# Five modulation totals move from the weight stream to three stage borders

## The chip, the cores and the metric

One core of one Trainium2 chip runs the whole program in one launch. The metric is the device time of that core in microseconds.

## The reference

Two two-layer transformers run one after the other on a sequence of 256 tokens of width 1024, in float32. The first has four stages: a hybrid mixer, a feed-forward (ffn 0), a dilated attention, and a feed-forward (ffn 1). Each stage n is wrapped in a modulation that comes from one condition vector `c` and a 1024x3072 matrix per stage:

```python
def modulation(c, w, b):
    return jnp.split(jax.nn.silu(c) @ w + b, 3, axis=-1)

def sandwich(x, mod, g_pre, g_post, fn):
    shift, scale, gate = mod
    h = rms_norm(x, g_pre) * (1.0 + scale[:, None]) + shift[:, None]
    return x + gate[:, None] * rms_norm(fn(h), g_post)
```

The second transformer (a mixer of attention and state space, a mixture of experts, an mLSTM, a mixture of experts) has no modulation; the change doesn't touch it.

## The kernel before

**The stream.** All weights come as 504 pieces of 128x1024 (512 KB) in one fixed order. Pieces 0 to 27 belong to the hybrid mixer, 28 to 93 to ffn 0, 94 to 133 to attention, 134 to 199 to ffn 1. SyncE (its queue is SP) issues every load, in order, into four slots. ScalarE rounds a piece to its high part (`hi_to`, line 1502, tile WH), VectorE subtracts it from the piece for the low part (`lo_to`, line 2025, tile WL), and TensorE multiplies with both. ScalarE and VectorE work ahead of TensorE by up to `LOOK = 3` pieces; they do so inside their waits (`filled`). Nothing but this order sets when a piece is made.

**The modulation.** There are 12 parts (`ADA_PARTS`: a stage and 0 for shift, 1 for scale, 2 for gate). Part p has eight steps, one for each 128 rows of its matrix: VectorE multiplies the loaded 128x1024 slice by a column of silu(c) and adds it to an accumulator (`ada_step`, lines 2018 and 2022). `ada_plan` puts the steps behind given pieces, so VectorE makes a step right after the low part of that piece. The loads are spread over SP's queue by `ada_places`; a load into a slot waits until the step that read the slot before is done, and later parts (from step 80) have only two slots (tile AD).

**The total.** The accumulator still has to be summed over the 128 partitions. `ada_total` does this on TensorE in `piece()`, just ahead of the piece that the plan names. For parts 0 and 1 of a stage it is eight matmuls with a 128x128 slice of the accumulator as weights and one column as the moving operand. TensorE makes each float32 matmul in two passes, so these are 16 instructions. Parts 2 (gates) take two matmuls of 512 columns. Then VectorE adds the bias (`ada_end`), and for a scale also `(1 + scale) * gain`. All parts but part 1 share the accumulator ACC, so a part has to be totalled before the next one begins.

**A border.** Between stages the sums of squares have to go round: the last matmuls of a stage, squares on ScalarE, the residual on VectorE, squares again, a diagonal matrix for each half of the tokens (`diag`, on VectorE), turns of the activations through TensorE with that diagonal (line 654, `PSA<-T,XT`), scale and shift on ScalarE (`keep_features`, line 1491), and the split into high and low parts on VectorE (`split_features`, tile XHL). The first matmuls of the next stage wait for that split. While VectorE makes the diagonals, TensorE runs fillers, which are matmuls of 256 columns whose result nobody reads (`busy`, `PSA<-CT` or `PSB<-CT`). A filler is two instructions. Borders 1, 2 and 3 stand ahead of ffn 0, attention and ffn 1. `post` on VectorE makes the low part of the next stage's first piece (at border 2 also that of the second), and `pre` makes that of the second:

```python
            def pre(n):
                for m in range(2):
                    y = negated_root(st_pre, m, 8 * n + 2 + 2 * m)
                    V.wait()
                    V(ts(diag[:, m, :], ident, y, -1.0, ALU.mult, ALU.mult), s_diag)
                lo_to(ends[n - 1] + 1)
                split_features(n)
```

Attention uses the second half of the tile GHF for its output; ffn 1 uses none of it.

Of the kernel before, what the change touches and what calls it, by code (L numbers as in the profile page):

```python
# [7 lines left out]
ALU = mybir.AluOpType  # L8
# [6 lines left out]
P = 128  # L15
# [121 lines left out]
PLAN, FIRST = weight_plan()  # L137
# [19 lines left out]
STAGES = list(FIRST)  # L157
ADA_PARTS = [(0, 1), (0, 0), (1, 1), (0, 2), (1, 0), (2, 1), (2, 0), (1, 2), (3, 1), (3, 0), (2, 2), (3, 2)]
ROWS_LOADED = 12


ADA_BEHIND_LEVELS = (32, 33, 34, 35)
# [2 lines left out]
def ada_plan():  # L165


    step, total, end = {}, {}, {}
    at = 1
    for p in range(2, 12):  # L170
        n, part = ADA_PARTS[p]
        if p == 5:
            at = FIRST["ffn", 0] + 6
        if p == 10:
            at = FIRST["att"] + 2
        pieces = {3: (12, 12, 13, 13, 16, 17, 17, 18), 4: (22, 22, 22, 22, 23, 24, 25, 26),
                  9: (82, 83, 84, 85, 86, 87, 88, 88)}.get(p, range(at, at + 8))
        for k in range(8):
            if 8 * p + k not in ADA_BEHIND_LEVELS:
                step.setdefault(pieces[k], []).append(8 * p + k)  # L180
        last = pieces[7]
        if part == 2 and p != 3:
            last = max(last, FIRST[STAGES[n]] + ROWS_LOADED + 8)
        total[last + 1] = p
        if p != 3:
            end[last + (2 if p == 4 else 3 if p < 4 else 4)] = p
        at = last + (4 if p < 5 else 5)
    return step, total, end
# [174 lines left out]
def build(nc, a, out):  # L363
    ctx = ExitStack()
    with ctx:
# [57 lines left out]
        gring = Ring(4, [sig(f"s_bank{i}_filled").sem for i in (4, 5)], [sig(f"s_bank{i}_free").sem for i in (4, 5)])  # L423

        def ada_ring(p):
            return pring if p < 2 else gring if p == 3 else ring

        def par(name, a0=0, n=None, p=P):
            at, w = PO[name]
            n = w - a0 if n is None else n  # L430
            return PR[0:p, at + a0:at + a0 + n]
# [17 lines left out]
        def bank(b, lo=0, hi=512, p=P, p0=0):  # L449
            t = PSA if b < 4 else PSB  # L450
            o = (b % 4) * 512
            return t[p0:p0 + p, o + lo:o + hi]

        def quarter(t, b):

            return t[:, 512 * b:512 * b + 512]
# [33 lines left out]
        GLB, at = {}, 0  # L490
# [23 lines left out]
        ada_at += [AR[:, x:x + 1024] for x in range(1024, 5120, 1024)]  # L514
        ada_at += [AR[:, x:x + 1024] for x in range(7168, 13312, 1024)]
        ada_at += [AR[:, x:x + 1024] for x in (0, 5376)]
        accs = (ACC[:, :], AR[:, 1024:2048])

        tmp_at = {1: 15104, 3: 0}
        tmps = {j: [v3(AR[:, x + 512 * i:x + 512 * i + 512], 2) for i in range(2)] for j, x in tmp_at.items()}  # L520
# [129 lines left out]
        def _(e):  # L650
            taken = [0]

            def mm(o, l, r, start, stop, skip=False):
                return e.matmul(o, l, r, start=start, stop=stop, skip_group_check=skip)  # L654
# [6 lines left out]
            def use(tag, k=1, of=ring, fill=None, free=None):  # L661
                u = of.take(tag, taken[0] - 1, k, fill, free)
                for sem, n in u.before:
                    e.wait_ge(sem, n)
                return u

            def busy(count, b=None):


                prior = ring.prior[ring.i]  # L670
                if prior and b is None:
                    e.wait_ge(*prior)
                for _ in range(count):
                    mm(bank(ring.base + ring.i if b is None else b, 0, 256), ident, CT[:, 0:256], True, True)

            def ada_total(p):
                n, part = ADA_PARTS[p]
                acc = accs[p == 1]
                u = use(("ada", p), 2 if part == 2 else 1, of=ada_ring(p))
                e.wait_ge(s_adastep.sem, ada_count(8 * p + 7))  # L680
                if part == 2:
                    for half in range(2):
                        t = mm(bank(u.b + half), onesd, acc[:, half * 512:half * 512 + 512], True, True)
                else:
                    for f in range(8):
                        t = mm(bank(u.b, f, f + 1), acc[:, f * P:(f + 1) * P], onesd[:, 0:1], True, True)
                t.then_inc(u.fill[0], 1)

            def piece():
                n = taken[0]  # L690
# [139 lines left out]
            def pre(n):  # L830
                if n == 0:
                    into_features(STAGES[n], XT, (diag[:, 0, :], diag[:, 1, :]), [(s_diag.sem, 2)] * 2, 2)
                    return
                busy(17 if n == 1 else 13, 4 if n == 3 else None)
                into_features_by_tiles(n, diag, [(s_diag.sem, 2 * n + m + 1) for m in range(2)], 0)

            def wait_sums_read(stage):
# [85 lines left out]
                       x == ADA_BY_PE[0] and f == 0, False, skip=True)  # L923
            e.wait_ge(s_adastep.sem, ada_count(15))
            for f in range(8):
                t = mm(bank(shifts.b, f, f + 1), accs[1][:, f * P:(f + 1) * P], onesd[:, 0:1], False, f == 7, skip=True)
            t.then_inc(shifts.fill[0], 1)


# [555 lines left out]
        def _(e):  # L1485
# [28 lines left out]
            def square(out, src, sum_, bias=0.0):  # L1514

                A(act(out, src, ACTF.Square, bias=bias, scale=1.0 / 32.0, accum=sum_), s_sq)
# [7 lines left out]
            def pre(n):  # L1524
                for b in range(4):
                    if n:
                        e.wait_ge(s_xn.sem, 4 * (n - 1) + b + 1)
                    square((quarter(junk, 1) if b == 3 else bank(5 + b)) if n == 3 else bank(4 + b) if n else quarter(junk, b), quarter(XT, b), st_pre[:, b:b + 1])
                shift, sc = MC[:, n * 24:n * 24 + 8], MC[:, n * 24 + 8:n * 24 + 16]
                if n == 0:  # L1530
                    hi_to(0)
                e.wait_ge(*(ring if n else pring).uses["ada", ADA_PARTS.index((n, 0))].free)
                for j in range(8):
                    if n == 0 and j == 4:
                        hi_to(1)
                    keep_features(n, j, sc[:, j:j + 1], shift[:, j:j + 1])
# [474 lines left out]
        def _(e):  # L2011
# [4 lines left out]
            def ts(o, i, s1, s2, op0, op1=None):  # L2016
                if op1 is None:
                    return e.tensor_scalar(o, i, s1, None, op0)
                return e.tensor_scalar(o, i, s1, s2, op0, op1)
# [4 lines left out]
            def tt(o, i, j, op):  # L2024
                return e.tensor_tensor(o, i, j, op)  # L2025
# [7 lines left out]
            def lo_to(n):  # L2033
                while low[0] <= min(n, KNOWN[known[0]]):
                    m = low[0]
                    low[0] += 1
                    e.wait_ge(s_hi.sem, m + 1)
                    V(tt(lo_slot(m), raw_slot(m), hi_slot(m).bitcast(F32), ALU.subtract), s_lo)
                    for x in ADA_STEP.get(m, ()):
                        ada_step(x)  # L2040
                    if m in ADA_END:
                        ada_end(ADA_END[m])
                    for g in meanwhile:
                        next(g, None)
# [11 lines left out]
            def ada_step(x):  # L2056
                p, k = divmod(x, 8)
                i = ADA_PLACE[x]
                acc, w = accs[p == 1], ada_at[i]
                e.wait_ge(s_ada[i].sem, 16 * ADA_COUNT[x])  # L2060
                if k == 0:
                    V(ts(acc, w, csil_d[:, 0:1], None, ALU.mult), s_adastep)
                else:
                    e.wait_ge(s_adastep.sem, ada_count(x) - 1)
                    V(stt(acc, w, csil_d[:, k:k + 1], acc, ALU.mult, ALU.add), s_adastep)

            def ada_end(p):
                n, part = ADA_PARTS[p]
                u = ada_ring(p).uses["ada", p]
                if p == 4:  # L2070
                    e.wait_ge(*u.fill)
                else:
                    filled(u)
                if part == 2:
                    e.wait_ge(s_gate.sem, 48 * (n + 1))
                    V.wait()
                    ps, o = (PSA if u.b < 4 else PSB), u.b % 4 * 512
                    V.frees(tt(RS[:, :], ps[:, o:o + 1024], RS[:, :], ALU.add), u)
                    V.wait()
                    for half in range(2):  # L2080
                        V(tt(quarter(RS, half), quarter(RS, half), post_row[half], ALU.mult))
                    return
                m = MC[:, n * 24 + part * 8:n * 24 + part * 8 + 8]
                V.frees(tt(m, bank(u.b, 0, 8), par("adab", n * 24 + part * 8, 8), ALU.add), u)
                if part == 1:
                    V.wait()
                    V(stt(m, m, 1.0, par("npre", n * 8, 8), ALU.add, ALU.mult))
# [72 lines left out]
            def pre(n):  # L2160
                for m in range(2):
                    y = negated_root(st_pre, m, 8 * n + 2 + 2 * m)
                    V.wait()
                    V(ts(diag[:, m, :], ident, y, -1.0, ALU.mult, ALU.mult), s_diag)
                lo_to(ends[n - 1] + 1)
                split_features(n)

# [1067 lines left out]
```

## Time and profile before

| | us |
|---|---|
| median of 3 runs | 1470.08 (1467.49 to 1472.61) |
| profiled execution, its own time | 1477.99 |
| its span, first to last instruction | 1476.2 |
| TensorE matmul busy | 1419.5 (96%) |
| VectorE busy | 1141.5 (77%) |
| ScalarE busy | 819.6 (56%) |
| mean granted TensorE clock | 0.980 of 2.4 GHz |

The profile is of one execution. Busy times are sums of its instructions. Matmuls overlap, so a matmul's listed duration is longer than its place in the stream; the place is the distance from one start to the next. In a row of the timeline the brackets give the idle time of the engine ahead of the instruction and what ended it.

### The profile page before, as it was taken

The page shows a single profiled execution, that of the slowest core. Times are in us where ns is not written, and L with a number is a line of the kernel's source. Part 1 is how long each engine was busy: PE and PEld are TensorE (multiplying, and loading weights), DVE is VectorE, ACT ScalarE, POOL GpSimd, SP SyncE. Part 2 cuts the span into 40 slices and gives each one's busy share as a digit, 9 for nine tenths or more (in the row PEclk, how much of TensorE's full clock was granted, in tenths as well). Part 3 has the DMA queues.
Part 4 walks back from the last instruction along what each step waited for, and adds up shares of the span by engine and source line. Part 5 has one row for each costly group of instructions (what it writes and reads, how often), then busy time and mean ns, then how long its engine had stood idle before and what let it go on. Part 6 is the DMA issues. An engine that isn't in the chain of part 4 may idle for free.

```text
span 1476.2 us, 23563 instructions
## 1 busy us (share of the span) xinstructions
PE 1419.5 (96%) x9034; PEld 1256.0 (85%) x9034; DVE 1141.5 (77%) x1824; ACT 819.6 (56%) x1196; POOL 2.0 (0%) x6
## 2 busy tenths in 40 slices
PE   7989899999999999999999999999999999899997
PEld 7888788888898979999989878888879998788886
DVE  4898787887865657787467657799988966879997
ACT  1442444544544446455465446788766564678874
POOL 0000000000000000000000000000000000000000
PEclk7899999999999999999999999999999999999999
DMA  9982389987575524655635224899953544589992
GB/s 366 326 297 104 125 299 348 341 327 268 166 236 170 186 72 142 197 178 185 188 114 172 87 97 165 299 391 375 377 179 115 160 127 157 181 318 391 373 364 84
DMA packets 184515, 333.80 MB, mean 226 GB/s; under 512 B 13372, under 2 KB 127828, under 8 KB 184404
## 3 DMA queue, kind: packets, MB, share of 16 engines
q1 hardware_dynamic: 184404, 332.31, 64.6%
q8 instruction: 72, 1.18, 0.3%
q14 instruction: 39, 0.32, 0.1%
HBM read 331.18 MB, written 1.09 MB: 225 GB/s over the span
## 4 chain that ended last, share of the span: by engine, by line
PE 77%; DVE 12%; DMA 5%; ACT 3%; issue 3%; SPq 0%; DVEq 0%; ACTq 0%
PE PSA L654 16%; PE PSA L657 13%; PE PSA L659 13%; PE PSA L658 13%; PE PSB L657 6%; PE PSB L658 6%; PE PSB L659 6%; PE PSB L654 4%; DVE WL L2025 2%; DVE ACC L2022 2%; DMA AD<-ada_w 2%; DMA WR<-ffn_w_in 1%; ACT WH L1502 1%; DVE T L2025 1%; DMA WR<-hyb_w_in 1%
## 5 line engine op out<-in xcount | busy, mean ns | idle before, releaser
L2025 DVE TENSOR_TENSOR WL<-WR,WH 128x1024 fp32r<-128x1024 f32 x352 | 422.3, 1219 | 108.4 <-ACT WH L1502 107.5
L1502 ACT CAST WH<-WR 128x1024 fp32r<-128x1024 f32 x352 | 357.3, 1048 | 114.0 <-DMA WR<-hyb_w_in 45.5
L657 PE MATMUL PSA<-XHL,WH 128*128 128x256 f32 x976 | 284.1, 291 | 7.8 <-ACT T L1491 2.2
L658 PE MATMUL PSA<-XHL,WH 128*128 128x256 f32 x976 | 278.0, 285 | 0.0
L659 PE MATMUL PSA<-XHL,WL 128*128 128x256 f32 x976 | 277.8, 285 | 0.0
L657 PEld LDWEIGHTS PSA<-XHL,WH 128*128 128x128 f32 x976 | 188.9, 194 | 13.5 <-issue 5.4
L658 PEld LDWEIGHTS PSA<-XHL,WH 128*128 128x128 f32 x976 | 189.1, 194 | 0.9 <-issue 0.5
L2025 DVE TENSOR_TENSOR WL<-AR,WH 128x1024 fp32r<-128x1024 f32 x152 | 178.3, 1218 | 14.1 <-ACT WH L1502 14.1
L659 PEld LDWEIGHTS PSA<-XHL,WL 128*128 128x128 f32 x976 | 188.9, 194 | 0.0
L657 PE MATMUL PSB<-WH,GH 128*128 128x512 f32 x400 | 158.8, 397 | 2.1 <-DVE GL L2025 2.1
L658 PE MATMUL PSB<-WL,GH 128*128 128x512 f32 x400 | 156.6, 392 | 0.0
L659 PE MATMUL PSB<-WH,GL 128*128 128x512 f32 x400 | 156.5, 391 | 0.0
L1502 ACT CAST WH<-AR 128x1024 fp32r<-128x1024 f32 x152 | 151.5, 1049 | 4.0 <-PE PSA L659 4.0
L654 PE MATMUL PSA<-XHL,WH 128*128 128x512 f32 x336 | 118.8, 397 | 2.1 <-ACT T L1491 1.7
L657 PE MATMUL PSA<-WH,XHL 128*128 128x256 f32 (+1 forms) x352 | 116.2, 330 | 3.9 <-DVE AR L2022 2.7
L659 PE MATMUL PSA<-WH,XHL 128*128 128x256 f32 (+1 forms) x352 | 113.5, 322 | 0.0
L658 PE MATMUL PSA<-WL,XHL 128*128 128x256 f32 (+1 forms) x352 | 113.3, 322 | 0.0
L654 PE MATMUL PSA<-XHL,WL 128*128 128x256 f32 x336 | 94.3, 281 | 0.0
L657 PEld LDWEIGHTS PSB<-WH,GH 128*128 128x128 f32 x400 | 75.6, 189 | 19.5 <-issue 4.4
L659 PEld LDWEIGHTS PSB<-WH,GL 128*128 128x128 f32 x400 | 75.5, 189 | 16.2
L658 PEld LDWEIGHTS PSB<-WL,GH 128*128 128x128 f32 x400 | 75.5, 189 | 15.3 <-issue 0.5
L1491 ACT ACTIVATE AR<-PSA 128x256 f32<-128x256 f32 (+1 forms) x71 | 31.2, 442 | 102.3 <-PE PSA L659 102.2
(290 smaller groups left out, 2354.3 us busy)
## 6 DMA issues: line engine op xcount, KB each, us to landing
AR<-moe_w_gate_up SPq DMA_DIRECT2D x96, 512.0 KB, 6.0
WR<-ffn_w_in SPq DMA_DIRECT2D x88, 512.0 KB, 4.7
WR<-moe_w_gate_up SPq DMA_DIRECT2D x64, 512.0 KB, 5.6
AR<-ada_w SPq DMA_DIRECT2D x59, 512.0 KB, 9.1
AR<-moe_w_down SPq DMA_DIRECT2D x56, 512.0 KB, 6.5
WR<-ffn_w_out SPq DMA_DIRECT2D x44, 512.0 KB, 4.3
WR<-att_w_qkv SPq DMA_DIRECT2D x36, 512.0 KB, 4.9
AD<-ada_w SPq DMA_DIRECT2D x34, 512.0 KB, 6.1
```

Source lines behind the costliest of these rows:

```text
L654: return e.matmul(o, l, r, start=start, stop=stop, skip_group_check=skip)
L657: e.matmul(o, lh, rh, start=start, stop=False, skip_group_check=True)
L658: e.matmul(o, lh, rl, start=False, stop=False, skip_group_check=True)
L659: return e.matmul(o, ll, rh, start=False, stop=stop, skip_group_check=True)
L1491: return e.activation(o, i, f, bias=bias, scale=scale)
L1502: A(e.copy(hi_slot(m), raw_slot(m)), s_hi)
L2022: return e.scalar_tensor_tensor(out=o, in0=i, scalar=s, in1=j, op0=op0, op1=op1)
L2025: return e.tensor_tensor(o, i, j, op)
```

## The change

The totals of parts 4 (shift of ffn 0), 5 and 6 (scale and shift of attention), 8 and 9 (scale and shift of ffn 1) are no longer made in `piece()`. They are made at borders 1, 2 and 3, where fillers stood, and VectorE makes their `ada_end` there, behind the second diagonal. Parts 5, 6, 8, 10 and 11 get accumulators of their own that stay in use until then: halves of GHF and GLF and a stretch of AR. Part 11 shares a half of GHF with part 10 and with attention's output, so its steps move from behind pieces 119 to 126 to behind 134 to 141; the eight loads move from pieces 113 to 124 of SP's queue to 128 to 139. Parts 8 and 9 go to one bank (4), in columns 0 to 7 and 8 to 15; the fillers of border 3 use bank 5, and ScalarE's squares there move to banks 6 and 7 and to a scratch tile.

```diff
+ADA_AT_BORDER = {1: (4,), 2: (5, 6), 3: (8, 9)}
...
+        if p == 11:
+            at = FIRST["ffn", 1]
...
-        total[last + 1] = p
-        if p != 3:
+        at_border = any(p in ps for ps in ADA_AT_BORDER.values())
+        if not at_border:
+            total[last + 1] = p
+        if p != 3 and not at_border:
             end[last + (2 if p == 4 else 3 if p < 4 else 4)] = p
...
-            return pring if p < 2 else gring if p == 3 else ring
+            return pring if p < 2 else gring if p in (3, 8) else ring
...
-        accs = (ACC[:, :], AR[:, 1024:2048])
+        gh_half, gl_half = GHF[:, 1024:2048], GLF[:, 1024:2048]
+        acc_of = {p: ACC[:, :] for p in range(12)}
+        acc_of.update({1: AR[:, 1024:2048], 5: gh_half, 6: AR[:, 13312:14336], 8: gl_half, 10: gh_half, 11: gh_half})
...
-            def ada_total(p):
+            def ada_total(p, at=0):
...
                     for f in range(8):
-                        t = mm(bank(u.b, f, f + 1), acc[:, f * P:(f + 1) * P], onesd[:, 0:1], True, True)
-                t.then_inc(u.fill[0], 1)
+                        t = mm(bank(u.b, at + f, at + f + 1), acc[:, f * P:(f + 1) * P], onesd[:, 0:1], True, True)
+                if p != 8:
+                    t.then_inc(u.fill[0], 1)
...
-                busy(17 if n == 1 else 13, 4 if n == 3 else None)
+                if n == 1:
+                    ada_total(4)
+                    busy(13)
+                if n == 2:
+                    ada_total(5)
+                    busy(2)
+                    ada_total(6)
+                    busy(4)
+                if n == 3:
+                    ada_total(8)
+                    ada_total(9, 8)
+                    busy(6, 5)
                 into_features_by_tiles(n, diag, [(s_diag.sem, 2 * n + m + 1) for m in range(2)], 0)
...
-                    square((quarter(junk, 1) if b == 3 else bank(5 + b)) if n == 3 else bank(4 + b) if n else quarter(junk, b), quarter(XT, b), st_pre[:, b:b + 1])
+                    out = quarter(junk, b) if n == 0 else quarter(junk, b - 2) if n == 3 and b > 1 else bank((6 if n == 3 else 4) + b)
+                    square(out, quarter(XT, b), st_pre[:, b:b + 1])
...
-                e.wait_ge(*(ring if n else pring).uses["ada", ADA_PARTS.index((n, 0))].free)
+                shifts = pring.uses["ada", 1] if n == 0 else gring.uses["ada", 8] if n == 3 else ring.uses["ada", 2 * n + 2]
+                e.wait_ge(*shifts.free)
...
                     V(ts(diag[:, m, :], ident, y, -1.0, ALU.mult, ALU.mult), s_diag)
+                for p in ADA_AT_BORDER[n]:
+                    ada_end(p)
                 lo_to(ends[n - 1] + 1)
                 split_features(n)
```

## Rows read from the trace of the kernel before

**Rows 1.** Page, part 4: chain that ended last, share of the span by engine
```profile
PE 77%; DVE 12%; DMA 5%; ACT 3%; issue 3%; SPq 0%; DVEq 0%; ACTq 0%
```

**Rows 2.** Busy by stretch: length, PE, PEld, DVE, ACT, POOL, clock, DMA share, GB/s
```profile
180.00:376.00 196.00, 194.29 (x1054) 166.30 (x1055) 161.62 (x184) 94.53 (x119) 0.00 (x0) 1.00 0.87 310
386.00:554.00 168.00, 160.15 (x1237) 148.25 (x1237) 109.72 (x144) 73.22 (x114) 0.00 (x0) 1.00 0.55 173
564.00:590.00 26.00, 25.42 (x203) 24.66 (x202) 16.79 (x28) 16.88 (x24) 0.00 (x0) 1.00 0.63 196
```

**Rows 3.** Waits of TensorE in ffn 0 (180 to 376 us)
```profile
PE PSA L654 <- DVE WL L2025: 0.4, 1, 0.4
```

**Rows 4.** Timeline of TensorE: start, duration, instruction; a run at 15, a total at 221
```profile
15.21 4.64 PE L654 MATMUL PSB<-SM,AR 128*128 128x1 f32 x32
...
221.24 1.84 PE L654 MATMUL PSA<-CT,ACC 128*128 128x1 f32 x16
...
223.26 0.40 PE L658 MATMUL PSB<-WL,GH 128*128 128x512 f32 x1
...
223.50 0.39 PE L659 MATMUL PSB<-WH,GL 128*128 128x512 f32 x1
```

**Rows 5.** Timeline of TensorE at borders 1, 2 and 3: fillers and turns
```profile
175.75 3.81 PE L654 MATMUL PSA<-T,XT 128*128 128x128 f32 x32
...
376.01 5.78 PE L654 MATMUL PSA<-CT 128*128 128x256 f32 x26
382.24 3.81 PE L654 MATMUL PSA<-T,XT 128*128 128x128 f32 x32 [0.45 <-DVE T L2019]
...
560.42 3.81 PE L654 MATMUL PSA<-T,XT 128*128 128x128 f32 x32 [0.44 <-DVE T L2019]
```

**Rows 6.** Timeline at border 3: low part, scale and shift, first of the split
```profile
561.85 1.22 DVE L2025 TENSOR_TENSOR WL<-WR,WH 128x1024 fp32r<-128x1024 f32 x1
...
562.98 3.76 ACT L1491 ACTIVATE T<-PSA,MC 128x256 f32<-128x256 f32 x8 [3.62 <-PE PSA L654]
...
563.58 0.29 DVE L2154 CAST XHL<-T 128x256 fp32r<-128x256 f32 x1 [0.51 <-ACT T L1491]
```

**Rows 7.** Timeline of VectorE: a correction ahead of border 1, border 2's split
```profile
164.23 0.17 DVE L2025 TENSOR_TENSOR MC<-PSA,PR 128x8 f32<-128x8 f32 x1 [4.99 <-PE PSA L654]
...
385.40 0.29 DVE L2154 CAST XHL<-T 128x256 fp32r<-128x256 f32 x1 [1.64 <-ACT T L1491]
```

**Rows 8.** Timeline of VectorE in attention: steps of part 11
```profile
470.28 0.75 DVE L2018 TENSOR_SCALAR ACC<-AD,SM 128x1024 f32<-128x1024 f32 x1
...
498.05 1.28 DVE L2022 SCALAR_TENSOR_TENSOR ACC<-AD,SM,ACC 128x1024 f32<-128x1024 f32 x1 [2.94 <-DMA AD<-ada_w]
```

**Rows 9.** Loads of ada_w in attention, 386 to 430 and 465 to 505
```profile
DMA to landing us min/median/max: 4.1/5.6/6.1
...
DMA to landing us min/median/max: 4.5/5.4/7.6
```

**Rows 10.** Timeline of VectorE at the start of ffn 1: low parts, first two products
```profile
568.14 3.49 DVE L2025 TENSOR_TENSOR WL<-WR,WH 128x1024 fp32r<-128x1024 f32 x3
...
577.06 0.69 DVE L2025 TENSOR_TENSOR AR<-AR,PSA 128x512 f32<-128x512 f32 x1 [0.30 <-PE PSA L659]
...
588.58 0.69 DVE L2025 TENSOR_TENSOR AR<-AR,PSA 128x512 f32<-128x512 f32 x1 [1.84 <-PE PSA L659]
```

**Rows 11.** Timeline of TensorE in attention: a gap of its stream
```profile
503.01 0.39 PE L657 MATMUL PSA<-XHL,WH 128*128 128x256 f32 x1 [0.67 <-DVE AR L2473]
```

**Rows 12.** Stretches around clock changes, columns as in rows 2
```profile
15.20:17.60 2.40, 2.40 (x24) 2.39 (x22) 2.12 (x11) 0.00 (x0) 0.00 (x0) 1.00 1.03 410
17.60:24.40 6.80, 6.80 (x34) 6.80 (x34) 5.91 (x6) 0.00 (x0) 0.00 (x0) 0.50 1.03 411
27.80:44.90 17.10, 14.88 (x69) 14.59 (x69) 9.86 (x29) 7.63 (x12) 0.00 (x0) 0.50 0.87 315
154.10:157.50 3.40, 3.40 (x9) 2.65 (x9) 3.15 (x4) 2.24 (x3) 0.00 (x0) 0.50 0.14 33
```

More of the change, by code:

```diff
@@ L674, in busy @@
                     mm(bank(ring.base + ring.i if b is None else b, 0, 256), ident, CT[:, 0:256], True, True)
-            def ada_total(p):
+            def ada_total(p, at=0):
                 n, part = ADA_PARTS[p]
-                acc = accs[p == 1]
-                u = use(("ada", p), 2 if part == 2 else 1, of=ada_ring(p))
+                acc = acc_of[p]
+                if at == 0:
+                    use(("ada", p), 2 if part == 2 else 1, of=ada_ring(p))
+                u = ada_ring(p).uses["ada", p] if at == 0 else gring.uses["ada", 8]
                 e.wait_ge(s_adastep.sem, ada_count(8 * p + 7))
@@ L925, in _ @@
             for f in range(8):
-                t = mm(bank(shifts.b, f, f + 1), accs[1][:, f * P:(f + 1) * P], onesd[:, 0:1], False, f == 7, skip=True)
+                t = mm(bank(shifts.b, f, f + 1), acc_of[1][:, f * P:(f + 1) * P], onesd[:, 0:1], False, f == 7, skip=True)
             t.then_inc(shifts.fill[0], 1)
@@ L2058, in ada_step @@
                 i = ADA_PLACE[x]
-                acc, w = accs[p == 1], ada_at[i]
+                acc, w = acc_of[p], ada_at[i]
                 e.wait_ge(s_ada[i].sem, 16 * ADA_COUNT[x])
@@ L2068, in ada_end @@
                 n, part = ADA_PARTS[p]
-                u = ada_ring(p).uses["ada", p]
-                if p == 4:
+                at = 8 if p == 9 else 0
+                u = gring.uses["ada", 8] if p == 9 else ada_ring(p).uses["ada", p]
+                if p in ADA_AT_BORDER.get(n, ()):
                     e.wait_ge(*u.fill)
@@ L2083, in ada_end @@
                 m = MC[:, n * 24 + part * 8:n * 24 + part * 8 + 8]
-                V.frees(tt(m, bank(u.b, 0, 8), par("adab", n * 24 + part * 8, 8), ALU.add), u)
+                t = tt(m, bank(u.b, at, at + 8), par("adab", n * 24 + part * 8, 8), ALU.add)
+                if p == 8:
+                    V(t)
+                else:
+                    V.frees(t, u)
                 if part == 1:
```

## The prediction

> **What bounds the kernel now.** I read the chain that ended last first: TensorE carries 77% of it and VectorE 12% [rows 1]. Then the stages. From the first border (168 us) into ffn 1 TensorE is busy nearly all the time at the full 2.4 GHz, while VectorE has 9 to 58 us of slack in each stretch shown [rows 2]. So a microsecond of TensorE work taken out of the stream there should be a microsecond off the end, unless VectorE or a transfer is late. In ffn 0, where four of the five totals stand, TensorE waited 0.4 us for a low part [rows 3]; nothing else of weight was late.
>
> **What one total costs in the stream.** A total of part 0 or 1 is eight single-column products, each in two passes: 16 instructions, 1.84 us in one row, with a stream instruction straight in front and behind [rows 4]. From its start (221.24) to the start of the second stream matmul behind it (223.26) are 2.02 us; the same pair without a total in front is one spacing of 0.24 apart (223.26 to 223.50). So a total costs 1.8 us of the stream. There are five such rows of 1.84 us: those of parts 5, 6, 8 and 9 are all inside ffn 0; that of part 4 lies 6 us ahead of border 1, in a stretch where TensorE also ran without a gap, up to the border's fillers. Removed: 5 x 1.8 = **-9.0 us**. The five corrections that VectorE made in the stream (0.17 us an operation [rows 7], and their waits) go too, off the path.
>
> **What the borders pay.** While VectorE turns sums of squares into diagonals, TensorE runs fillers: 26 instructions take 5.78 us [rows 5], 0.222 each, 0.444 for one filler of two passes.
> - Border 1: 17 fillers become a total and 13: 1.8 + 5.8 = 7.6 for 7.5 us. The turns at 175.75 followed the fillers with no wait [rows 5], so +0.1 us.
> - Border 2: 13 fillers become two totals and 6 fillers: 3.6 + 2.7 = 6.3 us for 5.8 us plus the 0.45 us that TensorE waited for the diagonal [rows 5]: +0.1 us.
> - Border 3: the same sum, against 5.8 + 0.44: +0.1 us, if it is on the path at all (below).
>
> VectorE now makes the corrections behind the second diagonal: one operation at border 1, three at borders 2 and 3 (add, scale, add, each waiting for the one before). At 0.17 us [rows 7] and some 0.03 between them these are 0.2, 0.6 and 0.6 us. At border 2 they sit in its 1.64 us of idle time before the split [rows 7], at border 1 in the 0.5 us behind the low part that it makes there (the same pattern as the 0.51 us at border 3 [rows 6]). ScalarE, which now waits for the last of them, starts 1.1 us or more after the second diagonal (562.98, when VectorE had begun on the low part at 561.85 [rows 6]); all corrections are out by then. Cost at borders 1 and 2: nothing more. Without that cover it would be 0.2 and 0.6 us.
>
> **Part 11 moves, and that is the dear part.** Its eight steps stood behind pieces 119 to 126, in attention; they now stand behind 134 to 141, the first eight of ffn 1. The eight loads move with them, past 15 pieces in SP's queue; each still waits for the step two before it (two slots), and the next weight piece is queued behind it on SP. Piece 134 is split inside the post-norm, piece 135 between the diagonal and the feature split. So:
> - The first step (a plain multiply, 0.75 us in its row [rows 8]) falls into VectorE's idle time in the post-norm: nothing.
> - The second one, 1.28 us [rows 8], lies at border 3 between low part and split. Before: low part at 561.85, split at 563.58 after 0.51 us of waiting for ScalarE [rows 6]. After: 561.85 + 0.6 corrections + 1.22 low part + 1.28 step = 564.95. The first matmul of ffn 1 waits for the split. Here the delay is VectorE's, and the border's 0.1 on TensorE hides behind it: **+1.3 us**.
> - Steps 3 to 8. Each waits for its load, which could be issued only when the step two earlier had read the slot. Transfers of these matrices took 4.1 / 5.6 / 6.1 and 4.5 / 5.4 / 7.6 us (least, median, most) from issue to landing in attention [rows 9], and VectorE stood up to 2.94 us for one [rows 8]. The next low parts start at 568.14 [rows 10] + 1.3 = 569.4; one of them and the third step end at 571.9; then a load of L us, the fifth step (1.28), another L, the seventh step (1.28): 574.6 + 2L. Behind it stand the first product (0.69 [rows 10]), ScalarE's high part of it (0.6) and the high and low parts of piece 141 (about 2.2): piece 141 is ready at about 578.2 + 2L. TensorE asks for it when piece 140 is done. The first product waited for the end of piece 137 (577.06) and the second for the end of 141 (588.58) [rows 10]: 2.88 us a piece, so piece 141 began at 585.7, and begins at 587.0 with the 1.3 us. L = 4.1 gives 586.4: no stall. L = 7.6 gives 593.4: 6.4 us. I take L = 5.2, a little under both medians because ffn 1 moves longer rows: 588.6, **+1.6 us**.
> - Attention gets eight steps of VectorE back. TensorE waited there once behind them, 0.67 us (503.01, behind the last two steps, of which one had waited 2.94 us [rows 8, 11]): **-0.7 us**. The largest gap there belongs to part 10's gate, which stays.
>
> By the Trainium skill's page "DMA: Bandwidth & Descriptors", section "Anatomy of one DMA", a transfer costs about 2 us plus its bytes at 436 GB/s, which for 512 KB is an estimate of 3.2 us. The trace disagrees, its least being 4.1 us; by that rule the stall would be nothing and the sum 1.6 us lower.
>
> **The sum.** -9.0 + 0.1 + 0.1 + 1.3 + 1.6 - 0.7 = **-6.6 us**. The profiled execution took 1478.0 us (span 1476.2), so its like would take 1471.4; I subtract from the median of the runs, 1470.1, which lies 0.5% below it: **1463.5 us**. The accumulators' new places and the new places of ScalarE's squares change no count and no shape; I cost them at nothing, since the chain through the squares at border 3 would have to grow by 0.1 us to be seen beside VectorE's 1.3.
>
> **Rivals.**
> - *The loads are slow at ffn 1 (0.12).* Same mechanism, L near 7.6: the stall is 6.4 us instead of 1.6, sum -1.8, **1468.3 us**. For it: the slowest of the last loads in attention took that long [rows 9]. Against it: ffn 1's transfers have a load of 196 GB/s only [rows 2].
> - *The clock falls at a border (0.18).* At the start of the kernel TensorE went to 1.2 GHz at 17.6 us, in the middle of a run of 32 single-column instructions that began at 15.21 [rows 4], busy all the while [rows 12]. A total alone (16) never did that in the stream. Border 3 now has 32 in a row, border 2 has two runs of 16 with two fillers between. The shortest stretch at 1.2 GHz was 3.4 us (154.1 to 157.5 [rows 12]), which loses 1.7 us of progress. At border 3 up to about 1.5 us of that hides behind VectorE's later split; at border 2 nothing hides it. So sum -4.9, **1465.2 us**; with a stretch of 6.8 us (17.6 to 24.4) at border 2, 3.4 us, 1466.9. Against it: fillers stand right in front or behind. The Trainium skill, page "TensorE: Matmul & The Clock Gate", section "What's actually happening", ties the fall to idle windows. By that rule a border without idle time would keep its clock and this rival would be void; the rows at 17.6 us speak against taking it so.
> - *ffn 0 doesn't give its four totals back (0.10).* If the transfers (87% share, 310 GB/s [rows 2]) rather than TensorE set its pace, the weights only come as before: 7.2 us less gained, sum +0.6, **1470.7 us**: the change doesn't do what it says. Against it: TensorE waited 0.4 us for a piece in 196 us.
> - *The clock falls and stays down (0.05), slower.* At the start it stayed at 1.2 GHz from 27.8 to 44.9 us, 17.1 us [rows 12], which loses 8.5. At one border that gives -6.6 + 8.5 = +1.9; from two borders on it decides: +10.4, **1480.5 us**.
>
> **How the numbers follow.** Likeliest (0.55): 1463.5. Its own range, L from 4.1 (-1.6) to 6.2 (+2) and about 1.5 us of scatter of a median of runs that span 5.1 us: 1461 to 1466. All cases: low end 1460 (no stall, scatter), high end 1469 (slow loads or a fallen clock), which leaves out the last rival and part of the one before. A measurement of this kernel can't tell less than about 0.3%, 4.4 us, from no change: faster means under 1465.7. The likeliest case lies there at 9 in 10, the clock rival at 6 in 10, slow loads at 2 in 10: 0.50 + 0.11 + 0.02, and a little of the third: 0.65. Slower by over 4.4 us: the last rival and accidents, 0.07. Same: 0.28.
>
> **What would show it.** In the profile after: in ffn 0 no 16-instruction runs from the accumulators, and the stretch from border 1 to border 2 shorter by 7.2 us (rival three: same length, more waits for low parts). Border 3: split starts 1.3 us later behind the second diagonal, with a 128x1024 step in front of it. In the first eight pieces of ffn 1: steps waiting for loads of ada_w, and TensorE's gap before piece 141 (or none). Clock under 1.00 in the windows of borders 2 and 3 would be rival two. Wrong would be, above all: a stall elsewhere in the first pieces of ffn 1, or a stage before 554 us that doesn't keep the gain.

## The result and the profile after

| | before | after |
|---|---|---|
| median, first comparison (20 runs each) | 1471.11 | 1476.29 |
| median, second comparison (29 and 11 runs) | 1471.52 | 1474.39 |
| profiled execution, its own time | 1477.99 | 1473.62 |
| its span | 1476.2 | 1471.8 |

The ratio is 1.0034 [1.0023, 1.0045] in the first comparison and 1.0018 [1.0003, 1.0034] in the second. The kernel became slower by 3 to 5 us; I had forecast 6.6 us less. The two profiled spans say the opposite, and mislead: the profiled execution of before lay 7 us above its median, with 6.8 and 17.1 us at 1.2 GHz in its start [rows 12]. So I compare the traces by stretches between events that both kernels have. A border reaches from its first total or filler to the first matmul of the next stage.

| stretch, us | before | after | forecast | measured |
|---|---|---|---|---|
| end of the hybrid mixer (first matmul of its last product to border 1) | 14.44 | 12.49 | -1.8 | -1.95 |
| border 1 | 12.98 | 14.87 | +0.1 | +1.9 |
| ffn 0 | 194.75 | 190.92 | -7.2 | -3.8 |
| border 2 | 10.62 | 13.79 | +0.1 | +3.2 |
| attention | 167.57 | 166.57 | -0.7 | -1.0 |
| border 3 | 10.61 | 12.16 | +1.3 | +1.55 |
| ffn 1, to the first work of the second transformer | 209.71 | 211.12 | +1.6 | +1.4 |
| sum | | | -6.6 | +1.3 |

The part behind ffn 1, which the change doesn't touch, took 701.7 and 700.0 us; over all profiles it lay between 697.1 and 701.7. The page of after, engines and chain, shows nothing of this: TensorE has 79% of the chain where it had 77% [rows 1].

```profile
PE 1409.8 (96%) x8998; PEld 1246.2 (85%) x8998; DVE 1141.9 (78%) x1824; ACT 819.9 (56%) x1196; POOL 2.0 (0%) x6
...
PE 79%; DVE 11%; DMA 4%; ACT 3%; issue 2%; SPq 1%; DVEq 0%; ACTq 0%
```

The busy time by stretch, columns as in [rows 2]: first ffn 0, attention and the start of ffn 1, then a part of border 2 and one of border 3.

```profile
180.00:368.00 188.00, 184.60 (x976) 156.19 (x975) 156.57 (x165) 90.41 (x113) 0.00 (x0) 1.00 0.89 316
382.00:548.00 166.00, 159.36 (x1234) 147.90 (x1235) 100.57 (x134) 72.54 (x112) 0.00 (x0) 1.00 0.51 159
560.00:586.00 26.00, 24.28 (x196) 23.59 (x195) 21.68 (x31) 15.94 (x21) 0.00 (x0) 1.00 0.70 232
371.60:378.40 6.80, 6.80 (x25) 6.08 (x26) 4.20 (x21) 1.39 (x4) 0.00 (x0) 0.50 0.00 0
552.50:555.90 3.40, 3.40 (x10) 2.71 (x9) 2.95 (x16) 1.25 (x4) 0.00 (x0) 0.51 0.00 0
```

In ffn 0 TensorE is idle for 3.4 us. The row of before has 1.7 us of idle time [rows 2], but its window opens in border 1: ffn 0 began at 181.26 us there, and within it TensorE was idle for 0.4 us. In the two last rows TensorE is busy from end to end and has half its clock.

**Border 1.** The timeline of TensorE in after: the total of part 4, the fillers, the turns, the first matmul of ffn 0.

```profile
162.43 1.84 PE L661 MATMUL PSA<-CT,ACC 128*128 128x1 f32 x16
164.13 5.86 PE L661 MATMUL PSA<-CT 128*128 128x256 f32 x26
171.80 3.81 PE L661 MATMUL PSA<-T,XT 128*128 128x128 f32 x32 [1.80 <-DVE MC L2048]
177.31 0.47 PE L661 MATMUL PSA<-XHL,WH 128*128 128x512 f32 x1 [1.71 <-ACT T L1512]
```

And VectorE in the same place: first diagonal, second diagonal, the correction of part 4, the low part.

```profile
169.51 0.29 DVE L2042 TENSOR_SCALAR T<-CT,MC 128x128 f32<-128x128 f32 x1
...
171.18 0.29 DVE L2042 TENSOR_SCALAR T<-CT,MC 128x128 f32<-128x128 f32 x1
171.38 0.16 DVE L2048 TENSOR_TENSOR MC<-PSA,PR 128x8 f32<-128x8 f32 x1
```

Total and fillers ended at 170.0 as reckoned, and the first diagonal was there at 169.8. But the turns began at 171.80, and what let them go was the correction (MC), not the diagonal. The turns take all four banks of TensorE's ring at once, and one of these banks holds the total until `ada_end` has read it. `ada_end` stands behind the second diagonal. In before, the turns began at 175.75 us [rows 5], ahead of the second diagonal (176.99 us): those of the first half of the tokens needed the first diagonal only.

**Border 2.** TensorE in after: total, two fillers, total, four fillers, turns.

```profile
368.23 1.84 PE L661 MATMUL PSA<-CT,GHF 128*128 128x1 f32 x16
369.93 1.11 PE L661 MATMUL PSA<-CT 128*128 128x256 f32 x4
370.87 2.71 PE L661 MATMUL PSA<-CT,AR 128*128 128x1 f32 x16
373.45 3.76 PE L661 MATMUL PSA<-CT 128*128 128x256 f32 x8
377.00 4.43 PE L661 MATMUL PSA<-T,XT 128*128 128x128 f32 x32
```

The second total takes 2.71 us where the first takes 1.84, and the eight instructions of the last fillers 3.76, where 26 of them took 5.78 [rows 5]: the clock is at 1.2 GHz from 371.6, inside the second run of single-column products, to 378.4.

**Border 3.** VectorE in after: the last of the three corrections, the low part, the step of part 11 that I had placed there, the start of the split.

```profile
556.52 0.16 DVE L2048 TENSOR_TENSOR MC<-PSB,PR 128x8 f32<-128x8 f32 x1
556.60 1.22 DVE L2048 TENSOR_TENSOR WL<-WR,WH 128x1024 fp32r<-128x1024 f32 x1
557.73 1.28 DVE L2045 SCALAR_TENSOR_TENSOR GHF<-AD,SM,GHF 128x1024 f32<-128x1024 f32 x1
559.52 0.29 DVE L2182 CAST XHL<-T 128x256 fp32r<-128x256 f32 x1 [0.52 <-ACT T L1512]
```

The step is there, but the split behind it still waits 0.52 us for ScalarE, as it did before [rows 6]. ScalarE was late because the turns were, and they were late because of the clock. So the 1.55 us have nearly the size that I forecast, and mostly another cause (the experiments below give each its share).

**ffn 0.** The waits of TensorE, and the two larger gaps behind them.

```profile
PE PSA L661 <- DVE WL L2048: 3.4, 3, 2.0
...
260.94 0.50 PE L661 MATMUL PSA<-XHL,WH 128*128 128x512 f32 x1 [0.81 <-DVE WL L2048]
...
279.93 0.50 PE L661 MATMUL PSA<-XHL,WH 128*128 128x512 f32 x1 [2.00 <-DVE WL L2048]
```

Three gaps for low parts, 3.4 us, where there was one of 0.4 [rows 3]. The low part was late because the high part was, and that because its piece was: ScalarE in after, and below it two rows on the transfers issued from 235 to 250 us.

```profile
254.67 1.05 ACT L1523 CAST WH<-WR 128x1024 fp32r<-128x1024 f32 x1 [5.98 <-DMA WR<-ffn_w_in]
```

```profile
AR<-bias_rows SPq DMA_DIRECT2D x1, 3072.0 KB, 12.3
...
WR<-ffn_w_in SPq DMA_DIRECT2D x2, 512.0 KB, 10.2
```

The table of attention's biases, 3 MB in one transfer, stands in SP's queue among the pieces at place 52 of the stream. It was there before too (12.2 us to landing), and then just fitted.

**Start of ffn 1.** VectorE's steps of part 11 wait for their slices, and TensorE has a gap of 1.13 us ahead of piece 141, where I had expected 1.6. The second profile of this kernel has no such gap.

```profile
571.78 1.29 DVE L2045 SCALAR_TENSOR_TENSOR GHF<-AD,SM,GHF 128x1024 f32<-128x1024 f32 x1 [1.81 <-DMA AD<-ada_w]
...
575.43 1.29 DVE L2045 SCALAR_TENSOR_TENSOR GHF<-AD,SM,GHF 128x1024 f32<-128x1024 f32 x1 [1.23 <-DMA AD<-ada_w]
```

```profile
582.75 0.39 PE L664 MATMUL PSA<-XHL,WH 128*128 128x256 f32 x1 [1.13 <-DVE WL L2048]
```

### The profile page after: what moved, and what is told of

The parts are those of the page before. It is cut to its first block, busy times and chain, and to the rows that moved or that the text cites. A ratio compares the mean times of both kernels' runs of the same rounds, so it can differ in the third digit from the quotient of the medians.

```text
span 1471.8 us, 23490 instructions
## 1 busy us (share of the span) xinstructions
PE 1409.8 (96%) x8998; PEld 1246.2 (85%) x8998; DVE 1141.9 (78%) x1824; ACT 819.9 (56%) x1196; POOL 2.0 (0%) x6
## 4 chain that ended last, share of the span: by engine, by line
PE 79%; DVE 11%; DMA 4%; ACT 3%; issue 2%; SPq 1%; DVEq 0%; ACTq 0%
PE PSA L661 15%; PE PSA L664 14%; PE PSA L666 14%; PE PSA L665 14%; PE PSB L664 6%; PE PSB L665 6%; PE PSB L666 6%; PE PSB L661 4%; DVE WL L2048 2%; DMA WR<-ffn_w_in 1%; DMA AR<-ada_w 1%; DVE ACC L2045 1%; ACT WH L1523 1%; SPq L3076 1%; DVE AR L2048 1%
```

## The experiments

Every ratio is to the kernel before, with its 95% interval. Each kernel but `after_again`, `e3_p11_alone` and `e8_before_chunks` is an edit of after.

### The bank: corrections behind the first diagonal

```diff
                     V(ts(diag[:, m, :], ident, y, -1.0, ALU.mult, ALU.mult), s_diag)
-                for p in ADA_AT_BORDER[n]:
-                    ada_end(p)
+                    if m == 0:
+                        for p in ADA_AT_BORDER[n]:
+                            ada_end(p)
```

> The changed kernel with VectorE's corrections (ada_end) moved ahead of the second diagonal, nothing else. Theory A (the turns of borders 1 and 2 take all four banks of the ring, and the bank of the last total of the border comes free only with VectorE's correction, behind the second diagonal): the wait of 1.80 us ahead of the turns at border 1 goes; border 1, from its first total to the first matmul of ffn 0, takes 13.0 to 13.2 us instead of 14.88; border 2 gains up to 2 us unless the clock is down there; border 3, whose totals lie in another bank, stays at about 12.2 us or grows by up to 0.6. Whole kernel about 3 to 4 us faster than the changed one, so ratio to before 1.000 to 1.002. Rival (the diagonals themselves come late): the gap ahead of the turns stays, border 1 takes 14.9 us, no gain.

Border 1 of this kernel, TensorE:

```profile
164.12 1.84 PE L661 MATMUL PSA<-CT,ACC 128*128 128x1 f32 x16
165.82 5.86 PE L661 MATMUL PSA<-CT 128*128 128x256 f32 x26
171.81 3.81 PE L661 MATMUL PSA<-T,XT 128*128 128x128 f32 x32
```

The 1.80 us are gone. Border 1 takes 13.19 us (after 14.87), border 2 11.07 (13.79), border 3 12.16 as before the edit. In this profile the clock did not fall at border 2, so its 2.7 us there are not the bank's alone. The ratio is 0.9993 [0.9979, 1.0007], median 1470.79. The place of the correction cost border 1 1.7 us, and this is shown.

### The clock: fillers among the totals

```diff
+            def ada_total(p, at=0, fill=(), b=None):
...
+                        if f in fill:
+                            busy(1, b)
...
-                    ada_total(5)
-                    busy(2)
-                    ada_total(6)
-                    busy(4)
+                    ada_total(5, fill=(1, 4, 7))
+                    ada_total(6, fill=(1, 4, 7))
...
-                    ada_total(8)
-                    ada_total(9, 8)
-                    busy(6, 5)
+                    ada_total(8, fill=(1, 4, 7), b=5)
+                    ada_total(9, 8, fill=(1, 4, 7), b=5)
```

The number of fillers stays; border 1 has one behind each of the eight products and five more.

> The changed kernel with the same totals and the same number of fillers, but a filler after each single-column matmul pair at border 1 and after every third at borders 2 and 3. Theory B (the runs of single-column matmuls without fillers between make the clock fall to 1.2 GHz at borders 2 and 3): clock 1.00 in all three borders, totals at 2.4 GHz spacing; border 2 takes 12.4 us or so (the wait for the bank stays) instead of 13.79, border 3 as before 12.2 since VectorE's split sets it. Ratio to before about 1.002. Rival (the clock falls at a border by chance or for another reason, or single-column work counts as too little even with fillers between): clock under 0.9 again at border 2 or 3, same times as the changed kernel, ratio 1.0034.

The end of border 2 in this kernel:

```profile
374.41 0.68 PE L661 MATMUL PSA<-CT 128*128 128x256 f32 x2
377.11 5.44 PE L661 MATMUL PSA<-T,XT 128*128 128x128 f32 x32 [2.02 <-DVE MC L2049]
```

The totals keep their clock, so the fillers end at 375.09 and the wait for the bank shows in full, 2.02 us. Then the clock fell all the same, at 378.6 for 3.4 us, behind that idle time; border 2 takes 13.55 us, where I had expected 12.4. Border 3 takes 11.30 instead of 12.16. The ratio is 1.0017 [1.0001, 1.0032]. Both repairs together:

> The changed kernel with both repairs: corrections ahead of the second diagonal, fillers between the totals. Theory A and B together: border 1 13.1 us, border 2 10.8 to 11.2 us, border 3 11.2 to 11.5 us, clock 1.00 in all three; ratio to before 0.997 to 0.999, about 5 to 6 us faster than the changed kernel. Rival (the clock at the borders falls whatever stands there): border 2 or 3 at 12 us or more with the clock down, ratio 1.000.

Borders 2 and 3 of this kernel, whole:

```profile
368.80:379.90 11.10, 10.17 (x77) 9.33 (x76) 8.29 (x36) 5.35 (x17) 0.00 (x0) 1.00 0.16 47
546.20:557.50 11.30, 10.22 (x77) 9.38 (x75) 10.53 (x37) 5.83 (x18) 1.84 (x2) 1.00 0.07 21
```

Border 1, 2 and 3 take 13.20, 11.07 and 11.30 us, at full clock. The ratio is 0.9984 [0.9971, 0.9997].

What bank and clock cost at border 2 can be told apart with e7 (below), which has neither repair. In its profile the clock fell at 370.6 for 3.4 us and was back before the turns, which waited for the bank:

```profile
374.72 3.81 PE L661 MATMUL PSA<-T,XT 128*128 128x128 f32 x32 [0.35 <-DVE MC L2048]
```

They began 8.35 us into the border, as in e2, where no fall preceded them, against 6.68 in e1 and e5. So this fall cost nothing, and the border's 12.74 us hold the bank's 1.67 us above 11.07. The other 1.05 us of after's 13.79 are the clock's: there it stayed down for 6.8 us, into the turns, which took 4.43 us instead of 3.81. The wait for the bank hides a slow clock as long as the clock is back in time.

Over all profiles: where the single-column products stand in a row (after, after_again, e1, e4, e7) the clock fell in the totals or at most 0.5 us behind them in border 3 in 5 of 5 and in border 2 in 4 of 5; where fillers stand among them (e2, e5, e6, e9) it fell there in none of 4. The runs say the same without a profile. Each has its span and its mean clock, and (1 - clock) x span is the progress lost to the slow clock. Means over the runs, with a 95% interval:

| kernels | totals at the borders | runs | lost, us |
|---|---|---|---|
| before | none | 81 | 23.9 +- 0.6 |
| after, after_again | in a row | 31 | 29.2 +- 1.4 |
| e1 | in a row | 12 | 27.4 +- 2.2 |
| e4 | in a row | 12 | 28.8 +- 1.5 |
| e7 | in a row | 12 | 29.1 +- 2.3 |
| e2 | fillers among them, bank wait left | 12 | 26.3 +- 3.3 |
| e5 | fillers among them | 12 | 23.2 +- 2.3 |
| e6, e9 | fillers among them | 12 | 22.7 +- 2.3 |

The change lost 5.3 us more to the clock than before, and the fillers among the totals, with the bank repaired, take that back. Not all of a loss shows in the time, since some is hidden behind waits.

### Part 11 alone

```diff
# in the kernel before
+        if p == 11:
+            at = FIRST["ffn", 1]
```

> The kernel before with one part of the change alone: part 11's steps and loads at the first eight pieces of ffn 1 instead of in attention. Theory C (as predicted: the second step delays the split at border 3 by 1.3 us less the corrections, the loads' latency opens a gap of about 1.1 to 1.6 us ahead of piece 141, attention gains 0.7 us or a little more): border 3 takes 11.3 to 11.9 us instead of 10.61, ffn 1 is 1.1 to 1.6 us longer, attention 0.7 to 1.0 us shorter; in all +1 to +2 us, ratio 1.001. Rival (it is free, VectorE has slack in ffn 1): no gap ahead of piece 141, attention's gain remains, ratio 0.9995 or less.

VectorE at its border 3:

```profile
559.00 1.28 DVE L2024 SCALAR_TENSOR_TENSOR ACC<-AD,SM,ACC 128x1024 f32<-128x1024 f32 x1
560.20 0.49 DVE L2156 CAST XHL<-T 128x256 fp32r<-128x256 f32 x2
```

Here the split follows the step without a wait, and the first two casts follow each other without one; before, ScalarE held up the first by 0.51 us [rows 6]. The border grew by 0.36 us (I had expected 0.7 to 1.3), ffn 1 by 0.62, attention shrank by 1.05: about nothing in sum, where my terms make +2.2. But the shorter attention is not shown to come from the move. It takes 166.53 us in e8 (below) too, which leaves the steps of part 11 in attention: their last two slices landed in 5.3 and 6.0 us there, against 6.9 and 7.6 in before, VectorE waited 1.33 us for one of them instead of 2.94 [rows 8], and TensorE's gap of 0.67 us [rows 11] is gone. VectorE in e8:

```profile
492.34 1.28 DVE L2022 SCALAR_TENSOR_TENSOR ACC<-AD,SM,ACC 128x1024 f32<-128x1024 f32 x1 [1.33 <-DMA AD<-ada_w]
```

Against e8's attention the move costs 1.0 us in sum. In e3 TensorE had no gap ahead of piece 141; the slices of part 11 took 3.8 / 4.6 / 5.8 us to landing, against 4.5 / 5.0 / 6.5 in after. The ratio is 1.0012 [1.0000, 1.0023], in the middle a loss of 1.8 us.

### The bias table in ffn 0

First its load was put 32 pieces later, to place 84.

```diff
-                if n == FIRST["ffn", 0] + 24:
+                if n == FIRST["ffn", 0] + 56:
```

> The changed kernel with the 3 MB load of attention's bias table issued ahead of piece 84 instead of piece 52. Theory D (that load takes the transfers' time just when TensorE has gained two totals; the weights of pieces 56, 57 and 63 come late by 0.8, 0.6 and 2.0 us and 3.3 of the 7.2 us gained in ffn 0 are given back): no gap of TensorE in the pieces 54 to 66, ffn 0 takes 187.5 us or so from its first matmul to border 2 instead of 190.92. Ratio to before about 1.001. Rival (VectorE's steps are the limit there, or any loads at the peak rate): the gaps stay within 1 us of 3.4 in all, or move to another piece, and ffn 0 takes 190 to 191 us.

The waits of TensorE in ffn 0 of this kernel:

```profile
PE PSA L664 <- DVE WL L2048: 2.3, 2, 1.7
PE PSB L664 <- DVE GL L2048: 0.8, 1, 0.8
```

These gaps stand at 348 to 358 us; those at 257 to 280 are gone. So the gaps follow the transfer, but ffn 0 still takes 191.40 us, and the ratio is 1.0017 [1.0006, 1.0028]. My expected gain did not come: TensorE waits three times behind the 3 MB transfer at either place. So I cut it into eight of 384 KB, at places where no slice of `ada_w` is loaded.

```diff
-                if n == FIRST["ffn", 0] + 24:
+                if n in (48, 49, 50, 51, 60, 61, 62, 63):
+                    c = (48, 49, 50, 51, 60, 61, 62, 63).index(n)
...
-                    e.dma_start(v3(btab, 24), bass.AP(scratch, 0, [[1, P], [384, 24], [1, 256]])).then_inc(
-                        s_btab.sem, 16)
+                    e.dma_start(v3(btab, 24)[:, 3 * c:3 * c + 3, :],
+                                bass.AP(scratch, 3 * c * 384, [[1, P], [384, 3], [1, 256]])).then_inc(s_btab.sem, 16)
```

> The changed kernel with the bias table's load in eight pieces as above, and nothing else. Theory D: no gap over 0.6 us in ffn 0, 187.0 to 188.5 us instead of 190.92, and with the gaps goes the clock fall that sometimes follows them; ratio to before 1.000 to 1.001, borders as in the changed kernel. Rival: the gaps move, 190 to 191 us, ratio 1.002 or more.

> The kernel before with nothing but the bias table's load in eight pieces at stream places 48 to 51 and 60 to 63. It asks whether the last repair is worth anything without the change. Theory D: with all totals in the stream the weights were late once only, by 0.44 us, so ffn 0 gets at most 0.5 to 1 us shorter (194.75 to about 194.0) and the ratio is 0.999 to 1.000; what the eight pieces gained beside the change was a gain that the change had made and lost. Rival (the large load cost the kernel before as much): ffn 0 190 to 192 us, ratio 0.997.

All that TensorE waited for from 177 to 366 us in e7:

```profile
PE PSA L661 <- ACT T L1512: 1.7, 1, 1.7
```

That is the wait at border 1; ffn 0 itself has none. It takes 187.44 us, 7.3 less than before. The same edit in the kernel before (e8) gives 0.7 us (194.03), so 6.6 us of it are the four totals, 1.65 each where I had counted 1.8. e7 changes the size of the transfer and its places at once, and no run has the eight parts at place 52. For the size speaks e4: no slice of `ada_w` was issued there from the table's load (326.5 us) to 353 us, and the first two gaps came all the same. Ratios: e7 0.9996 [0.9982, 1.0010], e8 0.9989 [0.9978, 1.0001]. The e7 ratio is poor for such a gain because it still waits for the bank at borders 1 and 2 (14.87 and 12.74 us), because the clock fell twice in its attention (169.40 us; e9 166.33), and because its borders 2 and 3 still had the clock falls, here 3.4 and 6.8 us (border 3 took 13.82 us):

```profile
551.50:558.30 6.80, 6.80 (x21) 5.72 (x21) 6.27 (x23) 1.39 (x4) 0.00 (x0) 0.50 0.00 0
```

### Everything together

e6 is e5 with the table in eight parts and the steps of part 11 behind every second piece; e9 is the same kernel, run again beside e8.

```diff
+                  11: tuple(range(136, 152, 2))}.get(p, range(at, at + 8))
```

> As the kernel with both repairs, and besides the bias table's load in eight pieces of 384 KB at stream places 48 to 51 and 60 to 63, where no slices of ada_w are loaded, and part 11's eight steps behind every second piece from 136 to 150. Theory D (the one large load took the weights' time): no gap over 0.6 us in ffn 0, which takes 187.0 to 188.5 us; no clock fall there; ffn 1 0.5 to 1 us shorter than in the changed kernel and border 3 near 10.9. In all 7 to 9 us below the kernel before by the stretches: ratio 0.994 to 0.996. Rival (what counts is the bytes, and the slices of ada_w and the table together are too much in any order): gaps of 2 to 4 us elsewhere in ffn 0, ratio 0.997 or more.

> The kernel with all four repairs (corrections ahead of the second diagonal, fillers between the totals, the table's load in eight pieces, part 11 behind every second piece) once more, because its first ratio rests on few runs. Theory: ratio 0.993 to 0.996, ffn 0 187.5 us, border 1 13.2, border 2 11.1, border 3 10.8 us, clock 1.00 in all three borders. Rival (a lucky draw): ratio 0.997 or more.

| | before | e8 | e6 | e9 |
|---|---|---|---|---|
| border 1 | 12.98 | 12.97 | 13.19 | 13.18 |
| ffn 0 | 194.75 | 194.03 | 187.45 | 187.03 |
| border 2 | 10.62 | 10.61 | 11.08 | 11.07 |
| attention | 167.57 | 166.53 | 167.81 | 166.33 |
| border 3 | 10.61 | 10.62 | 10.79 | 10.77 |
| ffn 1 | 209.71 | 209.72 | 209.70 | 209.70 |
| median | | 1470.03 | 1461.87 | 1462.20 |

The ratios are 0.9939 [0.9920, 0.9957] and 0.9938 [0.9920, 0.9955], six runs each: 9.5 us faster than before, and faster than e8 by 7.8 us. The attention of e6 is longer by 1.5 us because the clock fell in it, at 458.9 us for 3.4 us, behind a gap of 2.19 us that all twelve profiles have; it fell behind that gap in e1, e4 and e7 too, and in the other eight not. The idea of the change was worth what it promised; the bank, the clock and the large transfer had taken it back.

### The change once more

> The changed kernel once more, unchanged, beside the others of this group. Theory: ratio 1.002 to 1.0045 again; the gap of 1.8 us ahead of the turns at border 1 and 3 to 3.5 us of gaps in pieces 54 to 66 of ffn 0 come back to the tenth, since nothing in them is chance; the clock at borders 2 and 3 falls again at one or both, for 3.4 or 6.8 us, and behind the 2 us gap of ffn 0 in some executions (the trace of one experiment had it, the first trace of the changed kernel did not). Rival (the scatter made the first result): ratio 1.000 or less.

It gave 1474.39 us, 1.0018 [1.0003, 1.0034], and the stretches of the first profile within about 0.2 us up to border 3. ffn 1 took 210.05 us, 1.1 less: the gap ahead of piece 141 is gone. Its neighbour e1, with the same gap of 2.00 us ahead of a piece in ffn 0, shows what the two profiles of after do not:

```profile
281.60:285.00 3.40, 3.40 (x13) 2.92 (x11) 3.40 (x4) 1.01 (x1) 0.00 (x0) 0.50 0.62 190
```

Right behind that gap the clock fell, and ffn 0 took 193.45 us instead of 190.92. So it was in e2 (279.6) and e5 (280.1).

## Why the prediction was wrong, point by point

- **"A total costs 1.8 us of the stream"**: right. The hybrid mixer gave 1.95 us for one, and ffn 0 in e7 is 6.6 us shorter than in e8, 1.65 for each of four.
- **"So a microsecond of TensorE work taken out of the stream there should be a microsecond off the end"**: this failed in ffn 0, by 3.4 of 7.2 us, since a transfer was late, the exception that the sentence itself names. I set rival three at 0.10 by "87% share, 310 GB/s" and one wait of 0.4 us, and both were read wrongly. 87% was a mean over 196 us; from 215 to 235 us it was 99%, as the first of the next rows shows. And one wait of 0.4 us does not mean slack: from the end of a low part to the first matmul that reads it I count 2.9 us for piece 56 in before, 1.5 to 2.0 for pieces 57 to 62, and 0.4 for piece 63, ahead of which TensorE waited. Two of the four totals, 3.6 us, stood ahead of piece 56 and were taken out. In e8, with the table in eight parts, the same pieces have 3.7 to 8.6 us. The other rows are after and e7 in the same place: as TensorE went faster, the queue moved more.

```profile
215.00:235.00 20.00, 20.00 (x114) 17.37 (x113) 15.55 (x18) 9.11 (x12) 0.00 (x0) 1.00 0.99 366
```

```profile
215.00:235.00 20.00, 20.00 (x106) 17.02 (x106) 15.36 (x16) 10.12 (x12) 0.00 (x0) 1.00 1.05 389
```

```profile
215.00:235.00 20.00, 20.00 (x108) 17.09 (x107) 14.20 (x16) 9.06 (x12) 0.00 (x0) 1.00 1.05 384
```

  Where the pieces came late, from 235 to 256 us, the queue moved less in after (322 GB/s) than in e7 (365), so it could have moved more than it did. What stood ahead of them was one large transfer: issued in that stretch, a piece of ffn_w_in took 9.8 us to landing in before, 9.9 in after and 6.6 in e7 (medians). The Trainium skill, page "DMA: Bandwidth & Descriptors", section "Two DMAs through the same engine are not ordered", says that within one queue of one DMA engine descriptors start in order; the later landing behind the large transfer (9.9 against 6.6 us) fits that, and I had not used it.
- **"Cost at borders 1 and 2: nothing more"**: the main failure. The borders grew by 1.9 and 3.2 us, of which the corrections behind the second diagonal cost 1.7 us each (e1 at border 1; e7 against e1 at border 2). I had asked whether the corrections delay VectorE or ScalarE, and not who else waits for what they read: a bank that TensorE's turns need. In the trace of before the corrections follow a total by microseconds in a stream that has other banks to go on with, so nothing shows there.
- **"The clock falls at a border (0.18)"**: it did, in both borders and nearly every time. What brings it on was right and the chance too small. The price was too large: at border 2 the clock stayed down for 6.8 us, for which I had 3.4 us of cost, but the wait for the bank hid most of it and 1.05 us show; at border 3 0.86 us show (12.16 against 11.30 us in e2 and e5). The row at 17.6 us [rows 12] deserved more weight than a total of 16 with full matmuls on both sides. So did the one at 27.8 us, a fall in the second of two runs of 16, with nothing between them:

```profile
25.60 1.84 PE L654 MATMUL PSB<-SM,AR 128*128 128x1 f32 x16
27.31 3.08 PE L654 MATMUL PSB<-CT,ACC 128*128 128x1 f32 x16
```

  I leaned on "fillers stand right in front or behind"; what helped were fillers within.
- **The steps of part 11, "+1.3", "+1.6" and "-0.7"**: mis-sized. e3 gives +0.36 and +0.62, and the -1.05 of attention appears in e8 without the move. The 1.28 us step took up the 0.51 us in which VectorE waited for ScalarE, and later waits in the split. The stall ahead of piece 141 is a matter of latency: none in e3, e2 and after_again, 1.0, 1.13, 1.5, 1.55 and 1.6 us in e4, after, e7, e1 and e5. The prediction's 3.2 us for a transfer, from the Trainium skill's page "DMA: Bandwidth & Descriptors", section "Anatomy of one DMA", is that page's fit for transfers issued through GpSimd; these are SyncE's, and the slices of part 11 took 3.8 us or more. At border 3 my 1.3 us agree with the 1.55 by accident: 0.86 are the clock's, 0.5 the step's (11.30 in e5, 10.78 in e6 and e9 with the step elsewhere), 0.2 the rest.
- **Stretches and runs.** The stretches of after add up to +1.3 us, the runs say +3 to +5. The profile of after lost 26.5 us to the clock by its mean clock, its 31 runs 29.2 on the mean; the stretches of before from border 1 to the end of ffn 1 have no fall at all. So the falls that come in some executions only (behind the 2.00 us gap, about 2 us where they came; in border 3, 3.4 us long in four profiles and 6.8 in e7, +1.7 us; in attention) go most of the way to the difference.
- **What stays open.** Why the clock falls in runs of single-column products is not shown, only that it does and that fillers among them avoid it. No profile has the bank repaired and the clock down at border 2. Whether it is the size of the table's parts or their places that spares TensorE is not separated.

## What to carry to other kernels

Before work is moved out of a stream, measure how early its inputs are, piece by piece; a stream without waits may have just as much slack as the work being removed, and one large transfer in a shared queue can use it up. When a result is moved to a place where banks or slots are all taken at once, list who takes the bank next, not only who reads the result. Two costs that overlap can hide each other: repair both before judging either. And look at the mean clock of every run: 81 against 31 runs showed a loss of 5 us that a pair of profiles hid.

## What was not expected of the hardware

- TensorE fell to 1.2 GHz while it was busy without a gap, in a run of single-column products at 371.6 us and 0.3 us behind one at 552.5 us; the like came at nine of ten borders with two totals in a row. With two 256-column instructions after every four or six of them it fell there in none of four profiles. The Trainium skill, page "TensorE: Matmul & The Clock Gate", section "What's actually happening", gives idle windows as the cause; the rows at 371.60 and 552.50 (6.80 of 6.80 and 3.40 of 3.40 us busy) disagree.
- One gap of 1.9 to 2.0 us in an otherwise full stream was followed by 3.4 us at 1.2 GHz in e1, e2 and e5, but not in after or after_again; one of 2.19 us in attention was in 4 of 12 profiles; the gap of 1.80 us at border 1 of after was followed by none.
- The 3 MB transfer held up 512 KB transfers behind it by some 3 us; the same bytes in eight transfers, at other places, held up nothing that TensorE saw, though pieces of ffn_w_out issued from 235 to 256 us took 8.5 us in e7 against 5.2 in after.
